# A state recurrence on one NeuronCore: the new state of each scan step made by VectorE instead of by products and a copy

## The chip, the cores and the metric

The kernel runs on one core of a Trainium2 chip. The metric is the device time of one execution in microseconds: the median of several runs, and beside it one execution that the hardware profiler recorded, from which all rows below come.

## What is computed

The program is a network of two blocks of layers. The change lies in the second block's RWKV mixer, in the scan over the sequence (256 tokens of context, then 512). The reference steps through the tokens with one matrix state per head, forwards and backwards:

```python
def _wkv_step(S, inp):
    r_t, w_t, k_t, v_t, a_t, b_t = inp
    sa = jnp.einsum('zbhvk,zbhk->zbhv', S, a_t)
    S = S * w_t[..., None, :] + sa[..., :, None] * b_t[..., None, :] + v_t[..., :, None] * k_t[..., None, :]
    return S, jnp.einsum('zbhvk,zbhk->zbhv', S, r_t)
```

The kernel computes it in chunks of 64 tokens, with a state `S` of 64 rows (k) and 64 columns (v). One step for one head is, with the names of the kernel:

```
x     = pairs2^T v + at^T S            # what the solver starts from
sa    = w * (R^T x)                    # R: the inverse of a unit triangular matrix of the chunk
y     = rt^T S + pairs3^T v + pairs1^T sa
S_new = diag(ee_j) S + bk1^T v + bk0^T sa
```

`ee_j` is a column of 64 decays, so `diag(ee_j) S` scales each row of the old state. The two directions are computed at once, on the partitions 0 to 63 and 64 to 127. There are 16 heads and 12 steps (4 of context, 8 of the sequence); the last step needs no new state.

## The kernel before

`rwkv_scan` goes through the 16 heads in a loop of passes. In pass `h` three things run interleaved: the matrices of head `h` are made (pair products, their masks, and the inverse R, grown in five levels of three groups of four steps, 15 turns of `grow_z`, copy, product, update and transpose); the walk of head `h - 1` goes through its 12 steps (the recurrence above); and the elementwise factors of head `h + 1` are made in slots between the turns. The passes 1 to 15 therefore carry the walks of heads 0 to 14. The walk of the last head runs after the scan in another function, `walk_finish`, with its own code.

Each engine has its order written out by hand as a list of calls in its own function; there is no planner at work but the table `WALK_PARTS` (L3542), which spreads the parts of the steps 3 to 11 over the 30 half turns of R. A step has three parts: state, solve and share. On TensorE:

- state, `walk_state` (L3959): the products into `x_psum`, of which the second reads the state `Sm` and waits for it (`sm_ready`, L3970), then the first shares of the new state into `ds_psum`: `bk1^T v` and, for steps 1 to 10, the diagonal product `eed_j^T Sm` (L3974);
- solve, `walk_solve` (L3976): the products with `Sm` for y, then `R^T X`, which waits for ScalarE's copy of x;
- share, `walk_share` (L3989): the products with `SA`, the last of them completes `ds_psum` and raises `ds_ready`.

On ScalarE `walk_x` copies x out of PSUM, `walk_sa` copies and scales sa, and `walk_sm` (L3720) waits for `ds_ready`, copies `ds_psum` to `Sm` and raises `sm_ready`. Between these stand the copies of the growing inverse (`copy_z`) and the exponentials and squares of the next head (`factor_part`, L3730).

VectorE has no part in the walk. In a pass it masks the pair products out of PSUM (`mask`, L3854), scales them (`scale`), adds the unit matrix and transposes (`add_eye`, `turn`), makes the bonus rows of the head (`add_bonus`, `split_block`, `add_shift`), and then in 15 turns updates R out of PSUM (L3922) and transposes it (L3878). Before and after each update it makes one factor of the next head (`factor_part`, L3809): two halves of `ka` (L3817), of `at_rt` (L3822), of `bh` (L3828) and so on. It works off its list in order.

A product `mmul` (L3938) is two matmuls on the two halves of the array; in fp32 the trace shows each as two records, so one product is four records of `MATMUL` and four of `LDWEIGHTS`. The tiles of the last head's walk lie in one block of memory, `walk_memory`, and serve in the scan as well: `Sm`, `X`, `SA`, and one of two or three buffers of the others appear in the rows under that name. The eight PSUM banks appear as `scan_bank`.

## Time and profile before

| what | value |
|---|---|
| time, median of 3 runs | 4086.34 us (4085.53 to 4090.6) |
| the profiled execution | 4084.82 us |
| its span, first to last instruction | 4083.0 us |
| TensorE busy | 3732.7 us, 91%, 32632 matmul records |
| VectorE busy | 2373.1 us, 58% |
| ScalarE busy | 1204.2 us, 29% |
| GpSimd busy | 1338.0 us, 33% |
| mean granted TensorE clock | 0.966 |

How to read it: the busy shares are an average over stages with different limits, and the scan is one stage of many. It lies between 2830 and 3437 us of the span. In the rows, PE is TensorE's matmuls, PEld its weight loads (they overlap the matmuls), DVE is VectorE, ACT ScalarE, POOL GpSimd and SP the queue that issues transfers. L3941 is line 3941 of the kernel. A row's start is in us from the first instruction.

### The profile page before, as it was taken

The page shows a single profiled execution, that of the slowest core. Times are in us where ns is not written, and L with a number is a line of the kernel's source. Part 1 is how long each engine was busy: PE and PEld are TensorE (multiplying, and loading weights), DVE is VectorE, ACT ScalarE, POOL GpSimd, SP SyncE. Part 2 cuts the span into 40 slices and gives each one's busy share as a digit, 9 for nine tenths or more (in the row PEclk, how much of TensorE's full clock was granted, in tenths as well). Part 3 has the DMA queues.
Part 4 walks back from the last instruction along what each step waited for, and adds up shares of the span by engine and source line. Part 5 has one row for each costly group of instructions (what it writes and reads, how often), then busy time and mean ns, then how long its engine had stood idle before and what let it go on. Part 6 is the DMA issues. An engine that isn't in the chain of part 4 may idle for free. (4 is left out here: it accounts for less than half of the span.)

```text
span 4083.0 us, 81415 instructions
## 1 busy us (share of the span) xinstructions
PE 3732.7 (91%) x32632; PEld 2680.4 (66%) x32632; DVE 2373.1 (58%) x3852; ACT 1204.2 (29%) x2660; POOL 1338.0 (33%) x1024
## 2 busy tenths in 40 slices
PE   8889999898999999899999997986999999799887
PEld 7667778647787898776444445753998898643332
DVE  4558973536985455564444456766887776623333
ACT  3352223344222322331111112222455454111112
POOL 4444443434445364571000001423555543000000
PEclk9999999999999999999999999998999998899999
DMA  4115542303444222346999992545333334399997
GB/s 129 53 53 185 179 156 78 103 1 134 172 179 139 81 74 75 106 150 267 419 420 420 420 420 112 175 139 185 86 82 78 94 74 157 142 403 421 421 421 313
DMA packets 231204, 787.80 MB, mean 193 GB/s; under 512 B 56008, under 2 KB 64024, under 8 KB 171136
## 3 DMA queue, kind: packets, MB, share of 16 engines
q1 hardware_dynamic: 225008, 764.12, 50.8%
q0 software_dynamic: 5328, 19.40, 1.2%
q8 instruction: 219, 3.59, 0.4%
q14 instruction: 73, 0.60, 0.0%
q10 hardware_dynamic: 576, 0.09, 0.0%
HBM read 736.15 MB, written 47.38 MB: 192 GB/s over the span
## 5 line engine op out<-in xcount | busy, mean ns | idle before, releaser
L2887 POOL DMA_INDIRECT moe0e_xg<-moe_h,moe_first_rows x20 | 18.9, 947 | 545.1 <-DVE moe_first_rows L3044 539.4
L3011 ACT ACT_TABLE_LOAD x32 | 41.1, 1283 | 520.2 <-PE moe1e_p_u L2957 263.3
L1227 DVE SCALAR_TENSOR_TENSOR f0u_ada<-hT,condition,f0u_ada 128x512 f32<-128x512 f32 x168 | 170.0, 1079 | 7.7 <-DMA hT<-in_ada_w_dram 7.3
L3941 PE MATMUL scan_bank<-scan_T,scan_off 64*64 64x64 f32 x3840 | 160.9, 221 | 12.9 <-issue 9.3
L373 POOL TENSOR_TENSOR gmi_w_lo<-gmi_rows_w,gmi_w_hi 128x512 fp32r<-128x512 f32 x64 | 120.2, 1878 | 159.7 <-ACT gmi_w_hi L415 159.7
L373 POOL TENSOR_TENSOR p_w_lo<-p_rows_w,p_w_hi 128x512 fp32r<-128x512 f32 (+3 forms) x88 | 113.2, 1288 | 159.3 <-ACT p_w_hi L415 159.3
L2887 POOL DMA_INDIRECT moe1e_xg<-moe_h,moe_first_rows x17 | 16.0, 939 | 449.4 <-DVE moe_first_rows L3044 443.7
L1159 POOL TENSOR_TENSOR f0u_w_lo<-f0u_w,f0u_w_hi 128x1024 fp32r<-128x1024 f32 x42 | 115.5, 2769 | 137.2 <-ACT f0u_w_hi L1175 137.2
L1227 DVE SCALAR_TENSOR_TENSOR f1u_ada<-hT,condition,f1u_ada 128x512 f32<-128x512 f32 x168 | 152.0, 972 | 14.2 <-DMA hT<-in_ada_w_dram 13.8
L1159 POOL TENSOR_TENSOR f1u_w_lo<-f1u_w,f1u_w_hi 128x1024 fp32r<-128x1024 f32 x42 | 115.1, 2761 | 135.9 <-ACT f1u_w_hi L1175 135.9
L3941 PEld LDWEIGHTS scan_bank<-scan_T,scan_off 64*64 64x64 f32 x3840 | 138.8, 136 | 15.2 <-issue 10.9
L2984 PE MATMUL moe0e_p_y<-moe_ring,moe0e_gatedT 128*64 128x512 f32 x608 | 137.3, 604 | 7.8 <-ACT moe0e_gatedT L3013 7.8
L373 POOL TENSOR_TENSOR rp_w_lo<-rp_rows_w,rp_w_hi 128x512 fp32r<-128x512 f32 x48 | 79.9, 1666 | 164.6 <-ACT rp_w_hi L415 164.6
L2984 PE MATMUL moe1e_p_y<-moe_ring,moe1e_gatedT 128*64 128x512 f32 x512 | 113.4, 595 | 10.8 <-DVE x L3040 9.4
L3782 ACT ACTIVATE scan_Z<-scan_bank 128x256 f32<-128x256 f32 x240 | 91.4, 381 | 97.2 <-PE scan_bank L3941 94.1
L3941 PE MATMUL scan_bank<-walk_memory 64*64 64x64 f32 x1708 | 114.5, 222 | 4.9 <-issue 3.2
L2957 PE MATMUL moe0e_p_g<-gm_uT,moe0e_xT 128*64 128x512 f32 x444 | 118.1, 600 | 0.8 <-ACT moe0e_xT L3005 0.8
L2957 PE MATMUL moe0e_p_u<-gm_uT,moe0e_xT 128*64 128x512 f32 x444 | 116.2, 592 | 0.0
L440 DVE CAST gmi_x_hi<-hT 128x768 fp32r<-128x768 f32 x64 | 42.9, 670 | 125.3 <-PE gmi_bank L362 124.9
L2984 PEld LDWEIGHTS moe0e_p_y<-moe_ring,moe0e_gatedT 128*64 128x64 f32 x608 | 50.0, 139 | 86.6 <-issue 71.0
L3697 POOL TENSOR_TENSOR scan_off<-scan_pairs,scan_join 128x256 f32<-128x256 f32 x120 | 99.6, 866 | 0.0
L2177 POOL TENSOR_TENSOR gmo_w_lo<-gmo_w,gmo_w_hi 128x512 fp32r<-128x512 f32 x64 | 95.1, 1505 | 13.7 <-ACT gmo_w_hi L2313 13.7
(894 smaller groups left out, 11509.4 us busy)
## 6 DMA issues: line engine op xcount, KB each, us to landing
moe_ring<-in_moe_w_down_dram SPq DMA_DIRECT2D x140, 1024.0 KB, 22.9
gm_uT<-in_moe_w_gu_dram SPq DMA_DIRECT2D x111, 1024.0 KB, 16.7
moe_ring<-in_moe_w_gu_dram SPq DMA_DIRECT2D x102, 1024.0 KB, 24.7
walk_memory<-in_moe_w_gu_dram SPq DMA_DIRECT2D x61, 1024.0 KB, 24.4
hT<-in_ada_w_dram SPq DMA_DIRECT2D x48, 1024.0 KB, 6.7
f0u_w<-in_ffn_w_gate_up_dram SPq DMA_DIRECT2D x22, 1024.0 KB, 4.9
f1u_w<-in_ffn_w_gate_up_dram SPq DMA_DIRECT2D x22, 1024.0 KB, 4.9
gmi_rows_w<-in_ga_w_in_dram SPq DMA_DIRECT2D x64, 256.0 KB, 2.7
```

What stands on the lines that cost most here:

```text
L373: nc.gpsimd.tensor_tensor(w_lo[t % 2][:, 0:width], w[t % RAW][:, 0:width], w_hi[t % 2][:, 0:width], ALU.subtract).then_inc(w_lo_made, 1)
L440: nc.vector.tensor_copy(x_hi[t % 2][:, tok], hT[:, k, tok]).then_inc(x_hi_made, 1)
L1159: nc.gpsimd.tensor_tensor(w_lo[u][:, g], w[:, g], w_hi[u][:, g], ALU.subtract).then_inc(lo_made, 1)
L1227: ins = V.scalar_tensor_tensor(out=acc[:, z, :], in0=src, scalar=cond[:, n * HALF + k, z:z + 1], in1=acc[:, z, :], op0=ALU.mult, op1=ALU.add)
L2177: nc.gpsimd.tensor_tensor(w_lo[s % RING][:, half[h]], raw[(2 * s + h) % RAW][:], w_hi[s % RING][:, half[h]], ALU.subtract).then_inc(w_lo_m ...
L2887: pool.indirect_dma_start(xg[:], None, H.h, bass.IndirectOffsetOnAxis(rows[:, 0:1], 0)).then_inc(gathered, 16)
L2957: mm = nc.tensor.matmul(p[r, :], xT[:, kd, r], weights(s, half, second)[:, k, g * HID:(g + 1) * HID], start=(kd == 0), stop=(kd == KD - 1) ...
L2984: mm = nc.tensor.matmul(p_y[n][r, :], aT[:, kh, r], ring[s, half][:, k, n * BANK:(n + 1) * BANK], start=(kh == 0), stop=(kh == KH - 1), sk ...
L3011: nc.scalar.activation(sg[:], p_g[:], ACT.Silu).then_inc(silu_ready, 1)
L3697: nc.gpsimd.tensor_tensor(off[n][:], strict(u, g), over4(join[:, l + 1, :]), ALU.mult).then_inc(s["off_ready"], 1)
L3782: A(Z[n % 2][:], quad(z_bank[n % 2]), ACT.Copy).then_inc(s["z_copied"], 1)
L3941: mm = nc.tensor.matmul(out[r], lhsT[r], rhs[r], start=start, stop=stop, skip_group_check=True)
```

## The change

The diagonal product leaves TensorE's list, `walk_sm` leaves ScalarE's, and VectorE gets an operation `new_state` that reads the sum out of PSUM, the old state and the decay column, and writes the new state: `Sm = ee_j * Sm + ds_psum`. For step 0, where there is no old state, it is a copy. It waits for `ds_ready` as the copy did, and raises `sm_ready`. The diagonal tiles `eed` are still made, since the turns of `bk` use them. `walk_finish` is as it was.

```diff
-                def walk_sm(w, j):
-                    if j < STEPS - 1:
-                        act.wait_ge(s["ds_ready"], w * (STEPS - 1) + j + 1)
-                        A(Sm[:], ds_psum, ACT.Copy).then_inc(s["sm_ready"], 1)
...
-                        (walk_x, walk_sa, walk_sm)[what](w, j)
+                        if what < 2:
+                            (walk_x, walk_sa)[what](w, j)
...
+                    def new_state(j):
+                        if walk is not None and j < STEPS - 1:
+                            dve.wait_ge(s["ds_ready"], walk * (STEPS - 1) + j + 1)
+                            if j == 0:
+                                V.tensor_copy(Sm[:], ds_psum).then_inc(s["sm_ready"], 1)
+                            else:
+                                dve.wait_ge(s["sm_ready"], walk * (STEPS - 1) + j)
+                                V.scalar_tensor_tensor(out=Sm[:], in0=Sm[:], scalar=ee[walk % 3][:, j:j + 1], in1=ds_psum, op0=ALU.mult, op1=ALU.add).then_inc(s["sm_ready"], 1)
+
+                    def new_state_at(p):
+                        if p in WALK_PARTS and WALK_PARTS[p][0] == 2:
+                            new_state(WALK_PARTS[p][1])
+
                     mask(0)
                     scale(0)
                     mask(1)
+                    new_state(0)
                     mask(2)
                     scale(1)
                     mask(3)
                     mask(4)
                     scale(2)
+                    new_state(1)
                     add_eye(0)
                     add_eye(1)
                     add_eye(2)
+                    new_state(2)
...
+                    new_state_at(-1)
                     for n in range(NZ):
...
                             factor_part(fc, ahead, 2 * n)
+                        new_state_at(2 * n)
                         dve.wait_ge(s["zr_ready"], h * NZ + n + 1)
                         V.tensor_tensor(R[u][:, g4, :], R[u][:, g4, :], quad(zr_bank[n % 2]), ALU.add).then_inc(s["zr_added"], 1)
                         if l < LEVELS - 1:
                             dve.wait_ge(s["zr_added"], h * NZ + n + 1)
                             turn(g)
+                        new_state_at(2 * n + 1)
                         if ahead is not None:
                             factor_part(fc, ahead, 2 * n + 1)
...
                         mmul(ds_psum, bkT[u][:, j, 1, :], vs[u][:, j, :], stop=False)
-                        mmul(ds_psum, eed[w % 3][:, j, :], Sm[:], start=False, stop=False)
```

By the table the new states of steps 3 to 10 stand at the half turns 0, 3, 7, 10, 14, 17, 20 and 24. At an even half turn the new state stands behind the factor of that half turn and ahead of the update of R; at an odd one behind the transpose.

VectorE's list in a pass, from the second half of `ka` to the first half of `bh` (turns 3 to 5), before:

```order
L3817 SCALAR_TENSOR_TENSOR scan_ka<-head_k,head_cols,head_a 128x384
L3922 TENSOR_TENSOR scan_R<-scan_R,scan_bank 128x256
L3878 STREAM_TRANSPOSE scan_T<-scan_R 128x256
L3822 SCALAR_TENSOR_TENSOR walk_memory<-head_k,scan_negkk,scan_e_exc 128x384
L3922 TENSOR_TENSOR scan_R<-scan_R,scan_bank 128x256
L3878 STREAM_TRANSPOSE scan_T<-scan_R 128x256
L3822 SCALAR_TENSOR_TENSOR walk_memory<-head_k,scan_negkk,scan_e_exc 128x384
L3922 TENSOR_TENSOR scan_R<-scan_R,scan_bank 128x256
L3878 STREAM_TRANSPOSE scan_T<-scan_R 128x256
L3828 TENSOR_TENSOR scan_bh<-scan_ka,scan_e_neg 128x384
```

and after, with the lines of the changed file:

```order
L3811 SCALAR_TENSOR_TENSOR scan_ka<-head_k,head_cols,head_a 128x384
L3934 TENSOR_TENSOR scan_R<-scan_R,scan_bank 128x256
L3872 STREAM_TRANSPOSE scan_T<-scan_R 128x256
L3881 SCALAR_TENSOR_TENSOR walk_memory<-walk_memory,scan_ee,scan_bank 128x64
L3816 SCALAR_TENSOR_TENSOR walk_memory<-head_k,scan_negkk,scan_e_exc 128x384
L3934 TENSOR_TENSOR scan_R<-scan_R,scan_bank 128x256
L3872 STREAM_TRANSPOSE scan_T<-scan_R 128x256
L3816 SCALAR_TENSOR_TENSOR walk_memory<-head_k,scan_negkk,scan_e_exc 128x384
L3881 SCALAR_TENSOR_TENSOR walk_memory<-walk_memory,scan_ee,scan_bank 128x64
L3934 TENSOR_TENSOR scan_R<-scan_R,scan_bank 128x256
```

The new state of step 5 (L3881, the first) stands between a transpose and `at_rt`, that of step 6 behind the second half of `at_rt`; nothing else has moved.

TensorE's list at step 4's state in the same pass (`scan_R,scan_Z` is the product of turn 0, `scan_T,scan_off` the next `grow_z`), before:

```order
L3941 MATMUL scan_bank<-scan_R,scan_Z 64x64 x8
L3941 MATMUL scan_bank<-walk_memory 64x64 x2
L3941 MATMUL scan_bank<-walk_memory,scan_at_rt 64x64 x2
L3941 MATMUL scan_bank<-walk_memory 64x64 x2
L3941 MATMUL scan_bank<-walk_memory,scan_eed 64x64 x2
L3941 MATMUL scan_bank<-scan_T,scan_off 64x64 x8
```

and after:

```order
L3954 MATMUL scan_bank<-scan_R,scan_Z 64x64 x8
L3954 MATMUL scan_bank<-walk_memory 64x64 x2
L3954 MATMUL scan_bank<-walk_memory,scan_at_rt 64x64 x2
L3954 MATMUL scan_bank<-walk_memory 64x64 x2
L3954 MATMUL scan_bank<-scan_T,scan_off 64x64 x8
```

The product that reads `scan_at_rt` is the one that waits for the state; the diagonal product behind it is gone.

## Rows read from the trace of the kernel before

**Rows 1.** Windows: us, busy (records) of PE, PEld, DVE, ACT, POOL, clock; passes 1-14.

```profile
2871.67:3400.34 528.67, 503.65 (x15519) 482.32 (x15515) 410.54 (x841) 271.69 (x840) 277.87 (x294) 1.00 0.33 82
```

**Rows 2.** Groups by line, same stretch: out<-in, shapes, count | busy us, mean ns | idle before.

```profile
L3922 DVE TENSOR_TENSOR scan_R<-scan_R,scan_bank 128x256 f32<-128x256 f32 x105 | 43.8, 418 | 39.8 <-PE scan_bank L3941 38.3
...
L3723 ACT ACTIVATE walk_memory<-scan_bank 128x64 f32<-128x64 f32 x154 | 34.2, 222 | 44.1 <-PE scan_bank L3941 43.7
...
L3941 PE MATMUL scan_bank<-walk_memory,scan_eed 64*64 64x64 f32 x360 | 27.1, 219 | 0.8 <-issue 0.8
...
L3861 DVE TENSOR_TENSOR scan_pairs<-scan_bank,scan_masks 128x512 f32<-128x512 f32 x28 | 19.3, 689 | 5.2 <-PE scan_bank L3941 5.2
```

**Rows 3.** Two lines of VectorE, same stretch: duration ns min/median/max, first and last start.

```profile
L3822 DVE SCALAR_TENSOR_TENSOR scan_at_rt<-head_k,scan_negkk,scan_e_exc x18: 575/1249/2048, 2889.1 to 3346.4; 128x384 f32<-128x384 f32 x18
...
L3892 DVE COPY scan_bonus<-scan_bank x14: 122/124/162, 2879.6 to 3371.4; 128x4 f32<-128x4 f32 x14
```

**Rows 4.** Waits, same stretch: engine, line, waited-for: us in total, times, longest.

```profile
PEld scan_bank L3941 <- issue: 21.5, 31, 2.0
...
PEld scan_bank L3941 <- ACT walk_memory L3723: 5.5, 20, 0.3
...
PEld scan_bank L3950 <- ACT walk_memory L3718: 4.4, 21, 0.2
```

**Rows 5.** Order of time, pass 8, step 1: start us, us, engine, line, operation, count.

```profile
3136.81 0.23 PEld L3956 LDWEIGHTS scan_bank<-scan_eed,scan_bh 64*64 64x64 f32 x4
...
3137.10 0.22 ACT L3723 ACTIVATE walk_memory<-scan_bank 128x64 f32<-128x64 f32 x1 [0.68 <-PE scan_bank L3941]
...
3137.62 0.23 PEld L3956 LDWEIGHTS scan_bank<-scan_eed,scan_kh 64*64 64x64 f32 x4
...
3137.71 0.42 DVE L3866 TENSOR_TENSOR scan_pairs<-scan_pairs,scan_w 128x256 f32<-128x256 f32 x1
...
3137.86 0.23 PEld L3941 LDWEIGHTS scan_bank<-walk_memory,scan_at_rt 64*64 64x64 f32 x4
```

**Rows 6.** Order of time, pass 8, step 6.

```profile
3151.54 2.04 DVE L3822 SCALAR_TENSOR_TENSOR walk_memory<-head_k,scan_negkk,scan_e_exc 128x384 f32<-128x384 f32 x1
...
3153.50 0.41 DVE L3922 TENSOR_TENSOR scan_R<-scan_R,scan_bank 128x256 f32<-128x256 f32 x1
...
3153.94 0.45 DVE L3878 STREAM_TRANSPOSE scan_T<-scan_R 128x256 f32<-128x256 f32 x1
3154.00 0.22 ACT L3723 ACTIVATE walk_memory<-scan_bank 128x64 f32<-128x64 f32 x1
3154.28 0.19 PEld L3941 LDWEIGHTS scan_bank<-walk_memory,scan_at_rt 64*64 64x64 f32 x4 [0.32 <-ACT walk_memory L3723]
...
3154.31 1.35 DVE L3822 SCALAR_TENSOR_TENSOR walk_memory<-head_k,scan_negkk,scan_e_exc 128x384 f32<-128x384 f32 x1
```

**Rows 7.** Order of time, pass 8, step 4, then step 7.

```profile
3147.48 0.45 DVE L3878 STREAM_TRANSPOSE scan_T<-scan_R 128x256 f32<-128x256 f32 x1
3147.58 0.22 ACT L3723 ACTIVATE walk_memory<-scan_bank 128x64 f32<-128x64 f32 x1 [0.55 <-PE scan_bank L3941]
...
3147.89 0.20 PEld L3941 LDWEIGHTS scan_bank<-walk_memory,scan_at_rt 64*64 64x64 f32 x4
...
3158.09 0.22 ACT L3723 ACTIVATE walk_memory<-scan_bank 128x64 f32<-128x64 f32 x1
...
3158.16 0.52 DVE L3828 TENSOR_TENSOR scan_bh<-scan_ka,scan_e_neg 128x384 f32<-128x384 f32 x1
...
3158.36 0.19 PEld L3941 LDWEIGHTS scan_bank<-walk_memory,scan_at_rt 64*64 64x64 f32 x4
```

**Rows 8.** Order of time, pass 5, step 3.

```profile
3029.27 0.22 ACT L3723 ACTIVATE walk_memory<-scan_bank 128x64 f32<-128x64 f32 x1
...
3029.54 0.94 DVE L3904 TENSOR_TENSOR rw_bonus<-rw_bonus,scan_shift 128x256 f32<-128x256 f32 x1
3029.58 0.20 PEld L3941 LDWEIGHTS scan_bank<-walk_memory,scan_at_rt 64*64 64x64 f32 x4
```

**Rows 9.** Order of time, pass 8, step 3.

```profile
3144.50 0.13 PEld L3941 LDWEIGHTS scan_bank<-walk_memory 64*64 64x64 f32 x1 [1.28 <-issue]
...
3145.08 0.25 PEld L3941 LDWEIGHTS scan_bank<-walk_memory,scan_at_rt 64*64 64x64 f32 x4
```

More of the change, by code:

```diff
@@ L3753, in walk_both @@
                             walk_sa(walk, j)
-                            walk_sm(walk, j)
                     def copy_turned(g):
@@ L3771, in body @@
                         walk_sa(walk, 2)
-                        walk_sm(walk, 2)
                     copy_turned(2)
```

## The prediction

> **What bounds the kernel now.** Read the page's slices first, then one stage. The change touches only the scan, and there only the passes that carry a walk, so the first view to open is the busy time of each engine between the first such pass and the last head [rows 1]: 14 passes in 528.67 us, 37.8 us each, TensorE busy 503.65, VectorE 410.54, ScalarE 271.69, clock 1.00 throughout. TensorE's busy share flatters it, because its matmuls overlap. One product of two 64x64 halves is four records, and where nothing is waited for, the eighth of eight starts 3137.62 - 3136.81 = 0.81 us behind the first [rows 5], 0.116 us a product, 0.029 us a record. The 15519 records of [rows 1] are thus 450 us of issue. TensorE's queue sets the pace 85% of the time; the other 80 us are waits. So a microsecond taken from TensorE's queue, or added to its waits, is a microsecond of the pass, unless another wait follows that would have absorbed it.
>
> The second view is the list of waits [rows 4]. TensorE's longest named waits are not on any engine but on "issue" (21.5 us in 31 places); those on the state copy are 5.5 us. Five of every six times the state is there, or nearly. The third view is the order of time around one state hand-over; that is where the change is decided.
>
> **What it removes.** Ten products a walk with the diagonal of the decay (steps 1 to 10), 150 in the 15 walks. The listed part is 360 records of 219 ns [rows 2], but what they cost is issue time: 10 x 0.116 = 1.16 us a pass, 17.4 us in all. That is on the path, since TensorE's queue is. It also removes 165 ScalarE copies of 222 ns [rows 2]. ScalarE is half idle, so these 37 us are not on the path as such. What they can give is that its next copies come sooner; TensorE's wait for ScalarE's solved rows is 4.4 us over 21 waits on L3950 [rows 4], the other waits of this kind are shorter. I credit 3 us for the stage, between 0 and 8.
>
> **What it adds.** 165 VectorE operations on 128x64 with an operand in PSUM. No such operation is in the trace. Its bounds are the 128x4 copy out of PSUM, 0.12 us [rows 3], and the add of 128x256 with a PSUM operand, 0.42 us [rows 2]. Between the 128x256 add (418 ns) and the 128x512 mask (689 ns) [rows 2] the slope is 1.06 ns a column, so 64 columns come to about 0.21 us, an estimate from these rows and the value taken. It equals ScalarE's 0.22, so the operation by itself costs nothing. VectorE has room for 165 x 0.21 = 35 us: it is busy 410 of 529.
>
> The Trainium skill ("VectorE: DVE Perf Modes", the section on the TRN2 errata) has 120 cycles plus one per column at 0.96 GHz for VectorE from PSUM to SBUF. At 512 columns that gives 0.66 us where the mask took 0.69, at 256 0.39 where the add took 0.42, so here the rows run some 0.03 us longer and they decide. By the page the new operation would be an estimated 0.19 us and the forecast some 3 us lower.
>
> **What it moves is the price.** ScalarE stood waiting for the finished sum with nothing queued ahead. VectorE reaches the new state only after whatever stands before it in its queue, and TensorE cannot start the next step's product with the state until then. So for each of the 11 steps compare three times: when the sum is done (ScalarE's copy starts), when VectorE's preceding operation ends, and when TensorE takes the state.
>
> Step 1 [rows 5]: sum done by 3137.10; the scale before the new state in VectorE's queue runs 3137.71 to 3138.13. New state at 3138.34; TensorE took it at 3137.86. Late by 0.5 us. Mask and scale depend on the pair products that TensorE issues just ahead, so this repeats in every pass.
>
> Step 0 has a mask (0.69) ahead of it, started shortly before the sum is done: 0.2.
>
> Step 4 [rows 7]: the transpose of a group ends at 3147.48 + 0.45 = 3147.93, new state at about 3148.1; TensorE took it at 3147.89. Late 0.25. Steps 5 and 8 stand behind a transpose as well, which always starts after the update of R that TensorE itself has just fed. For the three together 0.9.
>
> Step 7 [rows 7]: the half of bh runs 3158.16 to 3158.68, new state 3158.89, TensorE at 3158.36: 0.55.
>
> Step 6 [rows 6]: VectorE works without a pause from 3151.54: at_rt (2.04), update, transpose, at_rt again (1.35) to 3155.66; new state 3155.87; TensorE took it at 3154.28. Late by 1.6 here. But at_rt took these 2.04 and 1.35 only in this pass; the line has a median of 1.25 and a minimum of 0.58 [rows 3]. And TensorE arrives later by what it lost before. Together I take 0.5 for a typical pass.
>
> Step 3 [rows 8]: in this pass the shift of the bonus ends at 3029.54 + 0.94 = 3030.48, new state 3030.7 at the earliest, TensorE at 3029.58: 1.1. In the pass of [rows 5 to 7] TensorE stands 1.28 us in an issue wait just before [rows 9] and takes the state only at 3145.08, when the shift has ended; there it is about 0.2. Eight of the 14 passes are like [rows 8]. Average 0.7.
>
> Steps 2, 9 and 10: VectorE's preceding operation has ended, or TensorE comes later; nothing.
>
> Sum of a pass: 0.2 + 0.5 + 0.7 + 0.9 + 0.5 + 0.55 = 3.35 us of new waiting. Less 1.16 us of products: +2.2 us. In 14 passes +31 us. The last pass has no factors for a following head, steps 6 and 7 are free there: 0.2 + 0.5 + 0.7 + 0.9 - 1.16 = +1.1. Together +32, less 3 for ScalarE: **+29 us**. The walk of the last head is not changed.
>
> What hides nothing: after each of these waits TensorE's next wait is for a copy of a sum that it itself has just issued, so it moves along with it. Behind the new operation on VectorE stand the updates of R; TensorE needs those a group and a half later, and VectorE waits for TensorE in nearly every group anyway, so 0.21 us more there is covered.
>
> The sum is made against the profiled execution, 4084.8 us (span 4083.0): 4113.8. The median of the runs lies 1.5 us higher: **4115 us**.
>
> **Rivals.**
>
> TensorE's saving stands alone (faster). If VectorE is ready at all these places, only the products are gone: 4084.8 - 17.4 + 1.5 = 4069. It decides where VectorE's preceding operations end before the sums, and begins to win where the new waiting falls below 1.16 us a pass instead of 3.35. For it speaks that steps 2, 9 and 10 are like that and that TensorE, once late, gives VectorE time; against it that steps 1, 4, 5, 7 and 8 are late for a reason that travels with TensorE: VectorE's operation ahead is itself fed by TensorE just before. 12 in 100.
>
> The new waits swallow old ones (no change). TensorE loses 21.5 us to "issue" [rows 4], in pieces of up to 2.0 us; one stands in [rows 9]. If these are fetches of the instruction stream, which go on while TensorE stands, each new wait ahead shortens them. With all of them gone it is 4115 - 22 = 4093. It needs nearly every one to fall right behind a new wait, which is unlikely: 12 in 100. The Trainium skill ("Runtime: NRT & Kernel Launch", Instruction fetch mechanics) calls the cost of a boundary between instruction blocks mostly hidden; by that this rival would have nothing to give, but the rows show these waits, whatever they are.
>
> VectorE becomes the bound (slower still). The new operation can cost up to the 0.42 us of the wide add, and an operation that waits loses the overlap of 0.08 us with its predecessor. Eight late steps x 0.2 us x 15 passes = 24 us more: 4139. For it speaks the unbroken run of VectorE in [rows 6], against it that it idles in most other groups. 14 in 100.
>
> **How the numbers follow.** The forecast has 62 in 100: with its own bounds 4098 to 4130 (half or all of step 3 and 6, ScalarE 0 to 8). The range over the cases runs from 4082, which leaves out the saving alone, to 4138, which takes in most of the slowest: 80 in 100. A measurement here tells apart 0.2%, 8 us: faster is the first rival and a tail, 0.13; no change the second, 0.12; slower the rest, 0.75.
>
> **What would show it.** In the new profile: TensorE's waits named for VectorE's new-state line, 30 to 55 us in the scan, where 5.5 us stood for ScalarE's copy; a pass of about 40 us in place of 37.8; the new operation at 0.19 to 0.25 us; ScalarE's busy time down by 37 us; the issue waits at 15 to 22 us. The forecast is wrong if VectorE's new state starts within 0.05 us of the sum in steps 1, 4, 5, 7 and 8, or if the passes get shorter though these waits are there, which would mean that TensorE's queue did not set the pace.

## The result, and the profile after

The changed kernel takes **4127.9 us** (median of 4 runs, 4124.1 to 4138.02) where the kernel before took 4088.47 beside it: ratio **1.0095**, interval 1.0081 to 1.011. The forecast was 4115, slower, with a range of 4082 to 4138. The profiled execution is the longest of its runs, 4138.02 us, with a span of 4136.1. Of the 53 us between the two spans 9.3 lie ahead of the scan, in code that the change doesn't touch: the scan's first mask starts at 2848.0 us here and at 2838.7 before, and at 2837.6 when the changed kernel was profiled again (experiment 5). So this part belongs to the one execution, and what follows looks at the scan alone.

The page's busy times, with the counts of instructions:

```profile
PE 3746.1 (91%) x32032; PEld 2685.1 (65%) x32032; DVE 2432.2 (59%) x4017; ACT 1183.9 (29%) x2495; POOL 1337.2 (32%) x1024
```

600 matmul records are gone (150 products of four), 165 operations have gone from ScalarE to VectorE. TensorE is busy for longer all the same: 3746.1 for 3732.7.

The same stage as in [rows 1], the 14 passes from the first with a walk to the last head: the sum, five single passes and the pass of the last head. Columns as in [rows 1]; the first number behind the stretch is its length, the third from the end the granted clock.

```profile
2880.74:3447.44 566.70, 504.17 (x14957) 479.85 (x14954) 436.81 (x995) 250.42 (x686) 277.54 (x294) 0.97 0.31 76
...
2880.74:2920.44 39.70, 34.93 (x1073) 33.25 (x1070) 31.41 (x71) 17.95 (x49) 19.82 (x21) 1.00 0.14 40
2920.44:2962.26 41.82, 37.24 (x1074) 35.17 (x1071) 31.07 (x72) 17.90 (x49) 19.82 (x21) 0.96 0.33 81
2962.26:3001.63 39.37, 35.18 (x1074) 33.38 (x1070) 31.40 (x72) 17.96 (x49) 19.81 (x21) 1.00 0.33 77
...
3122.18:3163.97 41.79, 37.82 (x1075) 36.27 (x1074) 31.50 (x72) 17.88 (x49) 19.82 (x21) 0.92 0.32 77
...
3447.44:3483.81 36.37, 32.49 (x979) 30.49 (x974) 24.59 (x56) 13.96 (x43) 14.02 (x18) 1.00 0.10 29
```

And three passes of the kernel before, cut in the same way:

```profile
2871.67:2907.79 36.12, 35.52 (x1115) 34.05 (x1111) 29.90 (x61) 19.33 (x60) 20.02 (x21) 1.00 0.16 44
...
3248.63:3287.82 39.19, 37.03 (x1114) 35.58 (x1112) 29.36 (x60) 19.25 (x60) 19.42 (x21) 0.96 0.34 82
...
3400.34:3433.02 32.68, 31.99 (x1019) 31.05 (x1014) 22.02 (x45) 15.75 (x54) 13.95 (x18) 1.00 0.13 32
```

The stage is 566.70 - 528.67 = 38.0 us longer, the pass of the last head 36.37 - 32.68 = 3.7. Look at the clock: eight of the 14 passes after run at 1.00 and take 39.72 us on average, six have 0.96 or 0.92 and take 41.49. Before, 13 of 14 are at 1.00, 37.65 on average. At full clock a pass is therefore 2.07 us longer, 29.0 us in 14; the other 9 us are those of the passes with a lower clock (10.6 after, 1.5 before).

The same 38.0 can be split another way. TensorE's idle time, the length less its busy time, rose from 25.0 to 62.5 us: +37.5. Its busy time should have fallen with the products. In experiment 4 below, which has as few records and 1.00 in every pass, it is 490.62 us, 13.0 less than in [rows 1]. Here it is 504.17: +13.6, in the passes with a lower clock, where a matmul takes longer. (The passes at 1.00 above have 34.93 and 35.18 us, those below it 37.24 and 37.82; the mean of experiment 4 is 35.04.) The two nearly cancel.

TensorE's waits in the same stage, total, times and longest ("issue" is time in which it waited for nothing that the profile shows):

```profile
PEld scan_bank L3954 <- DVE walk_memory L3881: 58.6, 78, 1.6
...
PE scan_bank L3954 <- DVE walk_memory L3881: 47.7, 76, 1.4
...
PEld scan_bank L3954 <- issue: 12.1, 16, 2.3
PE scan_bank L3954 <- issue: 10.2, 15, 2.1
...
PEld scan_bank L3963 <- ACT walk_memory L3718: 6.9, 24, 0.4
```

The wait for the new state (L3881) stands at 58.6 us on the weight loads where [rows 4] had 5.5, and the longest is 1.6 us where it was 0.3. "Issue" fell from 21.5 to 12.1, below the 15 to 22 of the forecast. The new operation itself, with its mean behind the bar, and the add of [rows 2] beside it:

```profile
L3934 DVE TENSOR_TENSOR scan_R<-scan_R,scan_bank 128x256 f32<-128x256 f32 x105 | 43.9, 418 | 49.3 <-PE scan_bank L3954 49.3
...
L3881 DVE SCALAR_TENSOR_TENSOR walk_memory<-walk_memory,scan_ee,scan_bank 128x64 f32<-128x64 f32 x140 | 36.4, 260 | 2.3 <-PE scan_bank L3954 1.3
...
L3878 DVE COPY walk_memory<-scan_bank 128x64 f32<-128x64 f32 x14 | 3.0, 214 | 0.0
```

VectorE waited for TensorE only 1.3 us in 140 new states: the sum was there, and VectorE was late. Pass 7 shows how, in order of time, steps 5 and 6 (start, duration, engine, line; in brackets TensorE's wait):

```profile
3140.93 1.81 POOL L3676 TENSOR_TENSOR scan_km<-head_k,scan_t 128x768 f32<-128x768 f32 x1
...
3141.12 0.24 DVE L3881 SCALAR_TENSOR_TENSOR walk_memory<-walk_memory,scan_ee,scan_bank 128x64 f32<-128x64 f32 x1
3141.28 1.88 DVE L3816 SCALAR_TENSOR_TENSOR scan_at_rt<-head_k,scan_negkk,scan_e_exc 128x384 f32<-128x384 f32 x1
...
3141.41 0.20 PEld L3954 LDWEIGHTS scan_bank<-walk_memory 64*64 64x64 f32 x4 [0.76 <-DVE walk_memory L3881]
...
3142.88 1.96 POOL L3681 TENSOR_TENSOR scan_kh<-scan_km,scan_e_neg 128x768 f32<-128x768 f32 x1
...
3143.34 0.55 PEld L3954 LDWEIGHTS scan_bank<-walk_memory,scan_Z 64*64 64x64 f32 x16
...
3143.89 1.35 DVE L3816 SCALAR_TENSOR_TENSOR scan_at_rt<-head_k,scan_negkk,scan_e_exc 128x384 f32<-128x384 f32 x1
...
3145.17 0.27 DVE L3881 SCALAR_TENSOR_TENSOR walk_memory<-walk_memory,scan_ee,scan_bank 128x64 f32<-128x64 f32 x1
...
3145.49 0.19 PEld L3954 LDWEIGHTS scan_bank<-walk_memory 64*64 64x64 f32 x4 [1.49 <-DVE walk_memory L3881]
...
3150.53 0.98 PEld L3954 LDWEIGHTS scan_bank<-walk_memory,scan_Z 64*64 64x64 f32 x16
```

Step 6's state waits behind `at_rt` (L3816) and TensorE stands 1.49 us. The same sixteen weight loads, of four products with `scan_Z`, take 0.55 us ahead of this wait and 0.98 behind it. The windows of this stretch show the clock (columns as above, clock third from the end):

```profile
3136.24:3141.24 5.00, 4.32 (x146) 4.00 (x142) 3.88 (x10) 4.32 (x10) 5.00 (x7) 1.00 0.36 116
3141.24:3145.70 4.46, 2.93 (x86) 2.71 (x88) 4.42 (x7) 2.11 (x6) 3.46 (x2) 1.00 0.02 4
3145.70:3153.20 7.50, 7.50 (x173) 7.50 (x171) 3.85 (x12) 1.42 (x5) 0.00 (x0) 0.56 0.01 2
3153.20:3158.20 5.00, 4.82 (x159) 4.50 (x159) 3.23 (x11) 2.09 (x7) 0.00 (x0) 0.98 0.01 3
```

In the second window TensorE was busy 2.93 of 4.46 us; then the granted clock is at the lower of its two levels (1.2 in place of 2.4 GHz) for most of 7.5 us, and comes back while TensorE is busy without a pause. In all six passes with a lower clock the fall comes shortly behind the waits for the states of steps 5 and 6, 1.0 to 2.3 us after the second has ended.

### The profile page after: what moved, and what is told of

It is laid out like the page before. It is cut to its first block and busy times, and to the rows that moved or that the text cites. A ratio compares the mean times of both kernels' runs of the same rounds, so it can differ in the third digit from the quotient of the medians.

```text
span 4136.1 us, 80365 instructions
## 1 busy us (share of the span) xinstructions
PE 3746.1 (91%) x32032; PEld 2685.1 (65%) x32032; DVE 2432.2 (59%) x4017; ACT 1183.9 (29%) x2495; POOL 1337.2 (32%) x1024
## 5 line engine op out<-in xcount | busy, mean ns | idle before, releaser
L1227 DVE SCALAR_TENSOR_TENSOR f0u_ada<-hT,condition,f0u_ada 128x512 f32<-128x512 f32 x168 | 196.9, 1241 | 0.4 <-DVE f0u_ada L1227 0.4
L1227 DVE SCALAR_TENSOR_TENSOR f1u_ada<-hT,condition,f1u_ada 128x512 f32<-128x512 f32 x168 | 196.9, 1241 | 0.4 <-DVE f1u_ada L1227 0.4
L3697 POOL TENSOR_TENSOR scan_off<-walk_memory,scan_join 128x256 f32<-128x256 f32 x120 | 99.9, 869 | 0.0
```

What stands on the lines that cost most here:

```text
L1227: ins = V.scalar_tensor_tensor(out=acc[:, z, :], in0=src, scalar=cond[:, n * HALF + k, z:z + 1], in1=acc[:, z, :], op0=ALU.mult, op1=ALU.add)
L3697: nc.gpsimd.tensor_tensor(off[n][:], strict(u, g), over4(join[:, l + 1, :]), ALU.mult).then_inc(s["off_ready"], 1)
```

## The experiments

The theory: the new state is late because of its place in VectorE's list, behind operations that TensorE's own work feeds. The first rival: it is the operation, longer than the copy, or VectorE's load. The second: the removed products should have paid for it, and something swallowed them. Below, "waits" are TensorE's weight loads waiting for the state in the 14 passes. Each ratio goes by runs of the kernel before on the same chip, whose medians were 4088.47 to 4092.02 us, so it can differ by up to 0.2% from that of the times in the table.

| run | us | ratio to before (interval) | waits | passes at clock 1.00: number, us each |
|---|---|---|---|---|
| before | 4088.47 | 1 | 5.5 | 13, 37.65 |
| the change | 4127.9 | 1.0095 (1.0081 to 1.011) | 58.6 | 8, 39.72 |
| 1 copy on VectorE | 4131.95 | 1.0101 (1.0084 to 1.0117) | 45.7 | 5, 39.96 |
| 2 no products | 4080.59 | 0.9972 (0.9962 to 0.9982) | 5.5 | 9, 37.06 |
| 3 states first | 4082.97 | 0.9984 (0.9971 to 0.9998) | 14.9 | 12, 37.44 |
| 4 steps 4 to 10 first | 4094.01 | 1.0006 (0.9994 to 1.0017) | 31.0 | 14, 38.08 |
| 5 the change again | 4126.94 | 1.0079 (1.0065 to 1.0093) | 58.1 | 5, 39.95 |
| 6 steps 0, 1, 3 first | 4104.76 | 1.003 (1.0018 to 1.0042) | 37.8 | 8, 38.32 |
| 7 copy, first | 4093.77 | 0.9996 (0.9984 to 1.0008) | 8.2 | 10, 37.91 |
| 8 bonus later | 4093.81 | 1.0004 (0.9993 to 1.0014) | 11.6 | 12, 37.69 |
| 9 load only | 4093.91 | 1.0 (0.9991 to 1.0009) | 4.1 | 10, 38.17 |
| 10 before the split | 4085.93 | 0.9981 (0.9971 to 0.9991) | 8.1 | 11, 36.92 |
| 11 shift later | 4081.26 | 0.9977 (0.9966 to 0.9989) | 8.6 | 11, 37.11 |
| 12 states first again | 4084.47 | 0.9978 (0.9965 to 0.9992) | 12.1 | 10, 37.13 |

**1. Half of the change: the copy moves to VectorE, the products stay** (against the changed kernel).

```diff
-                                V.scalar_tensor_tensor(out=Sm[:], in0=Sm[:], scalar=ee[walk % 3][:, j:j + 1], in1=ds_psum, op0=ALU.mult, op1=ALU.add).then_inc(s["sm_ready"], 1)
+                                V.tensor_copy(Sm[:], ds_psum).then_inc(s["sm_ready"], 1)
...
                         mmul(ds_psum, bkT[u][:, j, 1, :], vs[u][:, j, :], stop=False)
+                        mmul(ds_psum, eed[w % 3][:, j, :], Sm[:], start=False, stop=False)
```

> The hand-over alone: the diagonal products stay on TensorE, and VectorE only copies the finished sum, at the same places in its queue as in the changed kernel. Queue theory (the loss is TensorE waiting for a state that VectorE reaches late; the removed products are worth their issue time): the changed kernel's loss plus the 16 to 17 us that the products' removal had given, so some 4128 + 16 = 4144 us, waits for the state 60 to 75 us in the passes 1 to 14. Rival (the products lie in the shadow of waits and their removal gives nothing): 4126 to 4131, as the changed kernel.

4131.95 us: the move alone costs all that the change cost. Its copies take 208 ns for the 260 of the fused operation, so the length of the operation isn't it either. And the products, back in the list, make the kernel hardly slower than the change (4127.9 and 4126.94): the waits are 45.7 us in place of 58.6. TensorE works off a product in time that it would otherwise wait. The queue theory's 4144 counted the products in full and was too high; the time lies nearer to the rival's figure.

**2. The other half: the products go, the copy stays on ScalarE.** In the kernel before:

```diff
-                        mmul(ds_psum, eed[w % 3][:, j, :], Sm[:], start=False, stop=False)
```

> The saving alone: ScalarE copies as before, and the 150 products with the diagonal are left out, so the decayed old state is missing from the recurrence in steps 1 to 10. Queue theory: 17 us less than before, about 4071 us; waits for the state on ScalarE's copy stay at 10 to 16 us. Rival (products in the shadow of waits): 4085 to 4090, with the waits longer by what the products took.

By the ratio that is 11.5 us less, not 17. TensorE's waits:

```profile
PEld scan_bank L3941 <- issue: 26.5, 30, 2.5
...
PEld scan_bank L3941 <- ACT walk_memory L3723: 5.5, 19, 0.5
PEld scan_bank L3941 <- ACT walk_memory L3714: 5.3, 20, 0.3
```

Issue waits went from 21.5 to 26.5, those on ScalarE's copy of x (L3714) stand at 5.3 us. A product is worth 11.5 / 150 = 0.077 us rather than its 0.116 of issue.

**3. The new states early.** The changed kernel, with each new state ahead of the operation that made it late: step 0 ahead of a mask, step 1 ahead of the last mask, step 3 between the split and the shift, the even half turns ahead of the factor, the odd ones ahead of the update.

```diff
-                    mask(1)
                     new_state(0)
+                    mask(1)
...
                     split_block()
+                    new_state_at(0)
                     add_shift()
...
+                        if n:
+                            new_state_at(2 * n)
                         if ahead is not None:
                             factor_part(fc, ahead, 2 * n)
-                        new_state_at(2 * n)
                         dve.wait_ge(s["zr_ready"], h * NZ + n + 1)
+                        new_state_at(2 * n + 1)
                         V.tensor_tensor(R[u][:, g4, :], R[u][:, g4, :], quad(zr_bank[n % 2]), ALU.add).then_inc(s["zr_added"], 1)
...
-                        new_state_at(2 * n + 1)
```

> The changed kernel with the new state earlier in VectorE's queue: step 0 ahead of the second mask, step 1 ahead of the last mask, step 3 ahead of the shift of the bonus, and from step 4 on ahead of the factor (even half turns) or ahead of the update of R (odd half turns). Queue theory: the waits for the state fall from 71 us to 5 to 20 us in the passes 1 to 14 and the time to 4070 to 4090 us. Rival (the operation itself and VectorE's 42 us of extra work slow the passes wherever it stands): still 4110 us or more, with TensorE waiting for R or its transpose instead.

4082.97 us, faster than both kernels, with the same operations on the same engines as the change. Its waits:

```profile
PEld scan_bank L3956 <- issue: 22.9, 36, 1.7
PEld scan_bank L3956 <- DVE walk_memory L3881: 14.9, 28, 1.2
```

The waits for the state went from 58.6 to 14.9, and the issue waits came back to 22.9, though the fused operation is no shorter here (269 ns). Only its place changed.

**4 and 6. Part of it early.** In 4 steps 0, 1 and 3 stand late again and the others first; in 6 the other way round (both diffs are against experiment 3).

```diff
-                    new_state(0)
                     mask(1)
+                    new_state(0)
...
                     split_block()
-                    new_state_at(0)
                     add_shift()
...
                             factor_part(fc, ahead, 2 * n)
+                        if n == 0:
+                            new_state_at(0)
```

```diff
-                        if n:
-                            new_state_at(2 * n)
                         if ahead is not None:
                             factor_part(fc, ahead, 2 * n)
+                        if n:
+                            new_state_at(2 * n)
                         dve.wait_ge(s["zr_ready"], h * NZ + n + 1)
-                        new_state_at(2 * n + 1)
...
+                        new_state_at(2 * n + 1)
```

> The same for the steps 4 to 10 alone; the steps 0 to 3 stand as in the changed kernel. These steps carry 3.1 of the 5.05 us of waits for the state per pass. Queue theory: the waits fall to about 2 us a pass (27 us in 14 passes), the time to 4128 - 40 = about 4088 us, between 4083 and 4098. Rival (VectorE's load): above 4115.

> Only steps 0, 1 and 3 earlier in VectorE's queue; steps 4 to 10 as in the changed kernel. The three carry 0.10 + 0.52 + 1.29 us of waits per pass; with the state ahead of the shift some 0.4 of step 3 should stay. Queue theory: 1.5 us a pass less, 22 us in 15 passes, about 4106 us (4100 to 4112). Rival (one wait replaces the other: TensorE is bound by VectorE's total work): no gain, 4120 or more.

4094.01 and 4104.76 us. From the change (1.0087, the mean of its two ratios) steps 4 to 10 give back 0.8%, steps 0, 1 and 3 some 0.6%, both together 1.0 to 1.1%. So it is no single step. In the first of the two all 14 passes have a clock of 1.00, in the second, where steps 5 and 6 are late, six have less.

**5. The change again**, on the chip of experiments 6 to 8.

> The changed kernel itself, beside the next three on one chip. Queue theory and rival alike: 4122 to 4134 us, waits for the state about 70 us in the passes 1 to 14; the profiled execution before the scan's first mask back at 2835 to 2842 us (it was 2848 in the first profile, in code that the change does not touch).

4126.94 us; waits 58.1; five passes at 1.00 with 39.95 us, nine below with 41.19. The stage is 570.4 us here, and the passes below 1.00 cost 9 x 1.24 = 11.1 us for the 10.6 of the first execution. The first mask starts at 2837.6 us, as expected.

**7. Experiment 3's places, experiment 1's halves**: the plain copy first in line, the products kept.

```diff
-                                V.scalar_tensor_tensor(out=Sm[:], in0=Sm[:], scalar=ee[walk % 3][:, j:j + 1], in1=ds_psum, op0=ALU.mult, op1=ALU.add).then_inc(s["sm_ready"], 1)
+                                V.tensor_copy(Sm[:], ds_psum).then_inc(s["sm_ready"], 1)
...
+                        mmul(ds_psum, eed[w % 3][:, j, :], Sm[:], start=False, stop=False)
```

> The early places of the third run, but with the diagonal products kept on TensorE and a plain copy on VectorE. Queue theory: the hand-over to VectorE then costs little, waits for the state 12 to 22 us against 11 before, so 4088 to 4098 us, and the distance to the third run's kernel is what the products are worth at these places, 5 to 12 us. Rival (VectorE's work slows the passes): above 4100.

0.9996, the time of before. The hand-over through VectorE is free when it comes first, and the products are worth the difference to experiments 3 and 12, 0.0012 and 0.0018: 5 to 7 us (the intervals overlap, so this is rough).

**8. Step 3's wait, taken away by moving split and shift back.** Against experiment 3:

```diff
                     add_bonus()
-                    split_block()
                     new_state_at(0)
-                    add_shift()
...
+                        if n == 0:
+                            split_block()
+                        if n == 1:
+                            add_shift()
```

> The third run's kernel, and the split of the weight block and the shift of the bonus moved from ahead of the first update of R to behind the first and the second transpose, so that step 3's new state has only the bonus products ahead of it. Queue theory: step 3's wait falls from 0.42 us to under 0.1, 4 to 6 us less than the third run: 4074 to 4082 us, 0.2 to 0.4 per cent less than before. Rival (the moved work makes steps 4 to 6 late): 4083 or more.

A miss. The wait of step 3 went, and the time rose to 4093.81:

```profile
PEld scan_bank L3958 <- issue: 16.4, 28, 1.6
PEld scan_bank L3958 <- POOL scan_off L3697: 15.0, 14, 1.5
PEld scan_bank L3958 <- DVE walk_memory L3881: 11.6, 25, 1.0
```

Once in nearly every pass TensorE now waits for a block that GpSimd masks (`scan_off`): 15.0 us where experiment 3 had 3.2. GpSimd makes these without a pause and ends 18.8 to 18.9 us into a pass in either version. TensorE, no longer late, runs into it. That tells why nothing was gained, not why 0.2% was lost: in the two profiled executions the stage differs by 2.7 us only (529.98 for 527.32), and the rest is not shown.

**9. VectorE's load without its place.** The kernel before, with 11 spare operations of 128x64 per pass at the change's places, whose results nobody reads:

```diff
+                    def new_state(j):
+                        if walk is not None and j < STEPS - 1:
+                            V.scalar_tensor_tensor(out=spare[:], in0=masks[:, 0, :], scalar=negkk[:, 0:1], in1=masks[:, 1, :], op0=ALU.mult, op1=ALU.add)
```

> The kernel before, products and ScalarE's copies as they were, with 11 spare VectorE operations of 128x64 per pass (fused, SBUF operands, nobody waits for their result) at the places where the changed kernel has its new states. It measures VectorE's load alone: 165 operations of some 0.2 to 0.25 us, 35 to 41 us of work. Theory of the place in VectorE's queue: no state waits for VectorE, and the load falls mostly into VectorE's idle time; -4 to +8 us (4084 to 4096 us, within 0.2%), TensorE's waits for the state stay near the 11 us of before. Rival, load as the bound: VectorE's own work is late everywhere, so at least 15 of the changed kernel's 39 us come back, 4105 us or more, with TensorE's waits on the masks, the shift and the turned blocks grown by as much.

Ratio 1.0. The spare operations (first row) and TensorE's waits (the others):

```profile
L3883 DVE SCALAR_TENSOR_TENSOR scan_spare<-scan_masks,scan_negkk 128x64 f32<-128x64 f32 x154 | 82.4, 535 | 0.5
```

```profile
PEld scan_bank L3956 <- issue: 22.4, 37, 1.9
PEld scan_bank L3956 <- POOL scan_off L3698: 6.4, 11, 0.9
...
PEld scan_bank L3956 <- ACT walk_memory L3724: 4.1, 14, 0.3
```

I had expected 0.2 to 0.25 us for one; they took 0.535 on average (why, the last section shows), twice the change's load (82.4 us for 39.4), and even that costs nothing measurable. The rival "VectorE becomes the bound" falls.

**10, 11, 12. Where step 3 and the split may stand.** Against experiment 3, 10 puts the new state ahead of the split; 11 does so too, and moves the shift behind the first turned block; 12 is experiment 3 once more.

```diff
                     add_bonus()
-                    split_block()
                     new_state_at(0)
+                    split_block()
                     add_shift()
```

```diff
                     add_bonus()
-                    split_block()
                     new_state_at(0)
-                    add_shift()
+                    split_block()
...
+                        if n == 0:
+                            add_shift()
```

> The version with the new states first, with step 3's new state also ahead of the block split (in that version it stands between the split and the shift). Queue theory: the wait for the state in step 3 falls from 0.42 us a pass to 0 to 0.2, 3 to 6 us in 14 passes, and the split and the shift start later by VectorE's wait for the sum, which the solve after them feels; where the solve has no slack, 3 to 8 us come back there. 4077 to 4086 us, likeliest the same as the version with the new states first (4083). Rival, that the split waits only on VectorE's own idle time: the whole 5 us gained, 4078 us.

> The version with the new states first, with step 3's new state ahead of the block split and the split right behind it, and the shift of the bonus moved behind the first turned block. Queue theory: the wait of step 3 is gone (0 to 0.2 us a pass from 0.42), but the shift comes later; when the bonus's product needs the shifted bonus at that place, as the version with both operations later showed (12 us more of waits on the shift and the turned blocks, 4094 us), the loss is between nothing and that: 4080 to 4094 us, likeliest 4086. Rival, that only the split was missed there: 4078 us.

> The version with the new states first once more, beside a kernel before on the same chip: whether its lead over the kernel before (0.9984, interval 0.9971 to 0.9998) holds. Queue theory: products gone saves 5 to 11 us, waits for the state 12 us more than before, issue waits about as before: 0.997 to 1.000, 4079 to 4088 us. Rival, that the lead was scatter: 1.000 to 1.002.

0.9981, 0.9977 and 0.9978: the lead of 0.2% over the kernel before holds, and the three can't be told apart. Experiment 11's waits:

```profile
PEld scan_bank L3957 <- issue: 18.9, 35, 1.8
PEld scan_bank L3957 <- DVE walk_memory L3881: 8.6, 18, 1.1
PEld scan_bank L3966 <- ACT walk_memory L3718: 6.4, 24, 0.6
PEld scan_bank L3957 <- POOL scan_off L3697: 4.1, 8, 0.9
```

With the wait of step 3 gone it gains no more than can be told apart: the waits for the state are 3.5 to 6.3 us shorter than in experiments 12 and 3, those for GpSimd 0.7 to 0.9 longer. Each of these versions beats the kernel before, by 7 to 9 us.

## Point by point

**The mechanism held**: the place in VectorE's list sets the price (experiments 3, 4, 6, 7, 9), TensorE's waits for the state rose to 58.6 us (55 was the upper end named), a pass takes about 40 us. The cause forecast, late in steps 1, 4, 5, 7 and 8, is what the trace has. But the sum of 29 us came out by terms of which several missed, and that it came near is in part luck.

**What bounds the kernel.** "The other 80 us are waits" was too much. TensorE is idle for 25.0 us in [rows 1], and all waits of its weight loads in that stretch come to 37. So 0.029 us a record is not the pace of every product; in the sum this pace was only used for the price of the products.

**The waits, 3.35 us a pass.** From the start of the weight load ahead to the start of the one that waits for the state, mean of the 14 passes, less the same in the kernel before: step 0 0.1 (forecast 0.2), step 1 0.52 (0.5), step 3 1.27 (0.7), steps 4, 5 and 8 1.1 (0.9), step 6 0.97 (0.5), step 7 0.33 (0.55). Together 4.3. The steps that failed are 3 and 6, as follows.

"Eight of the 14 passes are like [rows 8]. Average 0.7": the other six were to be as in the pass of [rows 9], where TensorE stood in an issue wait just ahead. In pass 8, that of [rows 9], the issue wait is gone. Nine of the 14 passes wait 1.3 to 1.6 us here, the others 0.4 to 0.9; pass 8 is one of the nine (split, shift, new state, and TensorE's wait):

```profile
3174.69 1.10 DVE L3919 TENSOR_TENSOR scan_w_lo<-scan_w_raw,scan_w_hi 128x512 fp32r<-128x512 f32 x1
...
3175.72 0.94 DVE L3914 TENSOR_TENSOR rw_bonus<-rw_bonus,scan_shift 128x256 f32<-128x256 f32 x1
...
3176.58 0.27 DVE L3881 SCALAR_TENSOR_TENSOR walk_memory<-walk_memory,scan_ee,scan_bank 128x64 f32<-128x64 f32 x1
...
3176.90 0.20 PEld L3954 LDWEIGHTS scan_bank<-walk_memory,scan_at_rt 64*64 64x64 f32 x4 [1.47 <-DVE walk_memory L3881]
```

Step 6's "at_rt took these 2.04 and 1.35 only in this pass" failed too, and by the trace of before: passes 6, 7 and 12 have the same pair. Pass 7:

```profile
3112.07 2.05 DVE L3822 SCALAR_TENSOR_TENSOR scan_at_rt<-head_k,scan_negkk,scan_e_exc 128x384 f32<-128x384 f32 x1
...
3114.85 1.35 DVE L3822 SCALAR_TENSOR_TENSOR scan_at_rt<-head_k,scan_negkk,scan_e_exc 128x384 f32<-128x384 f32 x1
```

The median of 1.25 in [rows 3] is over both halves, and over 18 of the 28 executions; the other ten stand under `walk_memory`. After the change the half ahead of the new state takes 1.35 us in 12 of 14 passes, for the reason in the last section, and twelve passes wait 1.0 to 1.5 us.

**From waits to time.** I charged each wait in full. On the matmuls the waits for the state are 47.7 us, not 58.6, since TensorE still works off what is ahead; and the issue waits there fell by 6.4 (from 16.6 in the trace of before to 10.2). So TensorE's idle time grew by 37.5 us where the forecast had 14 x 3.35 = 46.9, less 3. The second rival, that new waits swallow old ones, has a share in this: 9 us of [rows 4]'s 21.5 are gone. In the runs with short waits for the state they come back (22.9 in experiment 3). What an issue wait is, no run settles. The first rival, the saving alone, needed the new states to cost TensorE nothing: in the change that holds only in steps 2, 9 and 10, as forecast, and in experiments 10 to 12, where the waits for the state are down to 8 to 12 us, the stage is only 1 to 6 us shorter than before. The Trainium skill ("Runtime: NRT & Kernel Launch", Instruction fetch mechanics) calls a boundary between instruction blocks mostly hidden. In the traces here the waits without a named cause come to 9 to 27 us in the stage, and single ones reach 2 us and more; whether they are such fetches stays open.

**The products, 1.16 us a pass.** Alone they are worth 11.5 us, not 17.4 (experiment 2), with the states early 5 to 7, and at the change's places 2 to 9 by the ratios of 1.0101 against 1.0095 and 1.0079, whose intervals overlap. Work that is taken away ahead of a wait becomes in part a longer wait: 45.7 us with the products, 58.6 without.

**The operation, 0.21 us.** It took 0.260, the plain copy 0.214; 0.19 to 0.25 was named. The Trainium skill ("VectorE: DVE Perf Modes", the section on the TRN2 errata) led to an estimated 0.19 us. The copy is 0.02 us above that, the fused form 0.07, so the measurement decides. With some eight late steps a pass it is 0.4 us, and is in the waits above.

**ScalarE, 3 us.** Its busy time fell by 20.3 us, not 37, and TensorE's wait for its solved rows rose from 4.4 to 6.9. Nothing was gained there. The busy time fell by less than the 36.6 us of the copies because it counts an overlap once: the durations of all ScalarE's operations, added up, fell by 35.4 us (1319.4 to 1284.0), so the copies had run beside their neighbours.

**The clock, 0 us.** It was in no term. "Clock 1.00 throughout" was read from the mean of the stage before, and the sum kept it. Some 9 us of the stage's 38.0 are passes at a lower clock. But experiments 2, 9 and 12, with short waits for the state, have four or five such passes too, and before has one in the single execution shown; how much of the 9 us is the scatter between executions no run shows.

**The last pass, +1.1 us.** It took 3.7 more: the waits of steps 1, 3, 5 and 8 are all there, step 3 with 1.55.

So a pass at full clock is 2.07 us longer, and 2.2 less ScalarE's share was forecast. But waits charged in full, too dear a product and no relief from ScalarE offset each other. The stage and the last pass together grew by 38.0 + 3.7 = 41.7 us; what is left of the difference to the 29 us of the forecast is about the clock (9.0) and the last pass (2.6). The third rival at 4139 was nearest by time, but not for its reason: VectorE's load costs nothing.

## What to carry to other kernels

When a hand-over moves to another engine, list what stands ahead of it in that engine's list and how long that can take at worst, not in the pass at hand; if the receiver waits, put the hand-over first and the fillers behind it. Work removed from the bounding engine ahead of a wait is not all time saved, so a wait is to be shortened before the work is. And a wait on TensorE may cost more than its length, if the clock falls behind it: look at the clock pass by pass, not at its mean.

## What was not expected

**The clock falls behind some of the waits.** In the six passes the granted clock stood at the lower level for 3.4 us (the passes with 0.96) or 6.8 us (those with 0.92) behind the late states of steps 5 and 6. Passes 1, 11 and 13 have nearly the two waits of pass 7 (0.77 and 1.51 us there) and keep their clock, and pass 4 lost it behind 0.59 and 0.71 us, so the length of the waits alone doesn't decide it. In the kernel before the one such stretch came at the end of an issue wait of 1.7 us, and in experiment 6 three of eight came behind issue waits of 0.9 to 3.1 us. No run isolates this; experiment 4, whose waits total 31.0 us but where steps 5 and 6 are early, has none.

**GpSimd holds VectorE up.** Ahead of the late states of steps 3 and 6 stand operations with two SBUF operands. `at_rt` took 0.58 to 2.05 us before [rows 3], and in 54 of its 56 executions in the two traces it ends 0.41 to 0.42 us behind the end of an operation of GpSimd that was running when it began, as in pass 7 above: 3140.93 + 1.81 = 3142.74 and 3141.28 + 1.88 = 3143.16, then 3144.84 and 3145.24. The shift of the bonus ends 0.28 us behind one, in all 28. The two other executions of `at_rt` found GpSimd done, or nearly; one is in pass 12:

```profile
3344.67 1.81 POOL L3676 TENSOR_TENSOR scan_km<-head_k,scan_t 128x768 f32<-128x768 f32 x1
...
3346.47 0.61 DVE L3816 SCALAR_TENSOR_TENSOR scan_at_rt<-head_k,scan_negkk,scan_e_exc 128x384 f32<-128x384 f32 x1
```

0.61 us, a third of the 1.88. The new state, with one operand in PSUM, took 0.21 to 0.28 in every place. The spare operation of experiment 9 has the same size and two SBUF inputs, and took (ns: shortest, median and longest)

```profile
L3883 DVE SCALAR_TENSOR_TENSOR scan_spare<-scan_masks,scan_negkk x165: 241/279/1718, 2876.5 to 3443.6; 128x64 f32<-128x64 f32 x165
```

Of the 68 that took over 0.3 us, 56 end 0.08 to 0.09 us behind an operation of GpSimd that was running when they began; 80 of the other 97 found none running and took 0.24 to 0.29 us. The Trainium skill ("SBUF — State Buffer", Who interferes with whom) says that a VectorE instruction with two SBUF inputs and a GpSimd instruction that reads SBUF exclude each other, and that the one that started first makes the other wait. The rows agree. So what makes the waits of steps 3 and 6 long is, by these rows, GpSimd, which holds VectorE up. This is read from the traces; no run took GpSimd's work away.
